# First projections from the input before its RMS norm, with the inverse norm applied to the results, on eight cores

### What is the reference?

```python
D_MODEL, SEQ, CHUNK, RWKV_HEADS, HEAD_DIM = 1024, 512, 64, 16, 64
h    = x * rsqrt(mean(x * x) + 1e-6) * pre_mix_g
proj = h @ w_in                        # q, k, v | r, k, v | low-rank w, a, g | branch gates
z    = z + (z_prev - z) * rwkv_shift   # token shift, of r, k, v and the low-rank columns
w    = exp(-exp(-softplus(-(w0 + tanh(wd) @ w_decay_up)) - 0.5))
a    = sigmoid(a0 + ad @ w_aaa_up)
kk   = k * k_k; kk = kk / max(norm(kk per head), 1e-12)
k    = k * (1 + (a - 1) * k_a)
# per token: S = S * w - (S kk)(kk a)' + v k';  y = S r
A    = sliding_window_attention(q, k, v)      # window of 2 chunks
m    = sigmoid(gA) * (A @ WbA) + sigmoid(gB) * (B @ WbB)
x    = x + rms_norm(m @ w_out)
x    = x + rms_norm(square(relu(rms_norm(x) @ w_up)) @ w_down)
```

### What was edited?

The split into high and low parts reads x as it lands, times the gain `pre_mix` only. The inverse norm is multiplied by VectorE into the result of each slab (`normal`), which writes `nk` or `nv`; what read the PSUM bank reads these. The squares of x are shared between GpSimd and ScalarE, and the matmul that sums them over partitions stands inside slab 1. The slabs have three slots. The multiplications that made the decay, `kp` and `be` are recast: three of them are Identity activations on ScalarE. The own keys and values are 8 matmuls of 256 columns with the tokens as the stationary operand, issued at m = 4, and two matmuls against the identity turn the keys back at m = 5. The low-rank matmuls are cut into 64x64 tiles, and the loops of the scores change order. The first slab's load is issued from ScalarE's queue.

```diff
-    raw = at_kib("raw", [2, KC, P], 10)
-    whi = at_kib("whi", [2, KC, P], 18, F32R)
-    wlo = at_kib("wlo", [2, KC, P], 26, F32R)
+    raw = [at_kib(f"raw{i}", [KC, P], k) for i, k in enumerate((10, 14, 176))]
+    whi = [at_kib(f"whi{i}", [KC, P], k, F32R) for i, k in enumerate((18, 22, 184))]
+    wlo = [at_kib(f"wlo{i}", [KC, P], k, F32R) for i, k in enumerate((26, 30, 188))]
...
+            after(sp, "w_lo", n - 2)
+            sp.dma_start(raw[n % 3][:], win_s[:, :, c0:c0 + P]).then_inc(S(f"w_raw{n % 3}"), 16)
...
-        slab(0, L0)
         slab(1, RK0)
...
+        slab(2, RV0)
...
+                sp.dma_start(kvw[:], win_s[:, :, K0:K0 + 2 * P]).then_inc(S("kvw_in"), 16)
+            if m == 6:
+                sp.wait_ge(S("kv_mm"), 2)
+                sp.wait_ge(S("beta_out"), 16)
...
+        for kc in range(4):
+            if kc % 2 == 0:
+                pool.wait_ge(S(f"x_in{kc // 2}"), 16)
+            TT(sqt[:, kc, :], xs[:, kc, :], xs[:, kc, :], ALU.mult).then_inc(S("p_sq"), 1)
+            if kc > 0:
+                pool.wait_ge(S("p_sq"), 2 * kc)
+                TT(sqs[:, 0, :], sqs[:, 0, :] if kc > 1 else sqt[:, 0, :], sqt[:, kc, :], ALU.add).then_inc(S("p_sq"), 1)
...
+            pool.wait_ge(S("k_sh"), m + 1)
+            pool.wait_ge(S("ka"), m + 1)
+            TT(kpo[:, m, :], tmp["kS"][:, OWN:T], tmp["ka"][:, OWN:T], ALU.mult).then_inc(S("kpo"), 1)
...
-        pe.wait_ge(S("sqs"), KC - 1)
-        mm(bank(7), ones[:], sqs[:], start=True, stop=True).then_inc(S("rms0_mm"), 1)
+        pe.wait_ge(S("w_lo"), 1)
+        for kc in range(KC):
+            pe.wait_ge(S("x_lo"), kc + 1)
+            slab_kc(0, 5, kc)
+        pe.wait_ge(S("w_lo"), 2)
+        for kc in range(KC):
+            if kc == RMS_AT:
+                pe.wait_ge(S("set"), 7)
+                pe.wait_ge(S("sqs"), 4)
+                mm(bank(7), ones[:], sqs[:, 1, :], start=True, stop=True).then_inc(S("rms0_mm"), 1)
+            slab_kc(1, 0, kc)
+        slab_mm(2, 3)
...
+        def own_keys():
+            pe.wait_ge(S("kvw_in"), 16)
+            pe.wait_ge(S("hown"), 2)
+            pe.wait_ge(S("beta_ev"), 1)
+            for kc in range(KC):
+                r = mm(bank(6)[:, 0:2 * P], hown[:, kc, :], kvw[:, kc, :], start=(kc == 0), stop=(kc == KC - 1))
+            r.then_inc(S("kv_mm"), 1)
...
+        def keys_back():
+            pe.wait_ge(S("kv_ev"), 2)
+            for g in range(2):
+                r = mm(bank(6)[:, P * (2 + g):P * (3 + g)],
+                       ktok[:, g].rearrange("p a b -> p (a b)"), ident[:], start=True, stop=True)
+            r.then_inc(S("kv_mm"), 1)
         for m in range(KC):
             pe.wait_ge(S("lora"), 3)
             pe.wait_ge(S("wl_in"), 32)
             after(pe, "tw", m)
-            mm(bank(1), wl[0:64, P * m:P * m + P], tl[0:64, :], start=True, stop=True).then_inc(S("w_mm"), 1)
             after(pe, "ta", m)
-            mm(bank(2), wl[64:128, P * m:P * m + P], tl[64:128, :], start=True, stop=True).then_inc(S("a_mm"), 1)
+            for i in range(2):
+                for e in range(2):
+                    o, rows = 64 * ((e + i) % 2), slice(64 * e, 64 * e + 64)
+                    r = mm(bank(1 + e)[o:o + 64, :], wl[rows, P * m + o:P * m + o + 64], tl[rows, :], start=True, stop=True)
+                    if i == 1:
+                        r.then_inc(S(("w_mm", "a_mm")[e]), 1)
             if m > 0:
                 if m == 4:
                     head_squares(0)
-                pe.wait_ge(S("k_sh"), m)
+                if m == 5:
+                    keys_back()
+                pe.wait_ge(S("nk"), m)
                 slab_mm(1 + 2 * m, 0)
-            if m in (5, 7):
-                spread_norms(m - 5)
-            after(pe, "v_sc", m)
-            after(pe, "v_sh", m)
-            slab_mm(2 + 2 * m, 3)
+                if m in (5, 7):
+                    spread_norms(m - 5)
+                pe.wait_ge(S("nv"), m + 1)
+                slab_mm(2 + 2 * m, 3)
+            if m == 4:
+                own_keys()
         head_squares(1)
-        pe.wait_ge(S("kvw_in"), 16 * 5)
-        pe.wait_ge(S("hown"), 1)
-        pe.wait_ge(S("k_sh"), KC)
-        for g in range(2):
-            for kc in range(KC):
-                r = mm(bank(0)[:, P * g:P * g + P], kvw[:, kc, P * g:P * g + P], hown[:, kc, :], start=(kc == 0),
-                       stop=(kc == KC - 1))
-        for kc in range(KC):
-            r = mm(bank(0)[:, 2 * P:3 * P], hown[:, kc, :], kvw[:, kc, 2 * P:], start=(kc == 0), stop=(kc == KC - 1))
-        r.then_inc(S("kv_mm"), 1)
...
-            for oo in range(2):
-                for mm_ in range(4):
+            for mm_ in range(4):
+                for oo in range(2):
...
+        act.dma_start(raw[0][:], win_s[:, :, L0:L0 + P]).then_inc(S("w_raw0"), 16)
...
+        def x_hi(kc):
+            if kc % 2 == 0:
+                act.wait_ge(S(f"x_in{kc // 2}"), 16)
+            A(r1h[:, kc, :], xs[:, kc, :], ACT.Copy, scale=col("pre_mix", kc)).then_inc(S("x_hi"), 1)
         act.wait_ge(S("par_in"), 16)
-        for i in range(4):
-            act.wait_ge(S(f"x_in{i}"), 16)
-            squares(2 * i, 2 * i + 2)
+        x_hi(0)
+        x_hi(1)
         w_hi(0)
+        for kc in range(2, KC):
+            x_hi(kc)
+        w_hi(1)
+        for kc in range(4, KC):
+            A(sqt[:, kc, :], xs[:, kc, :], ACT.Square).then_inc(S("sq0"), 1)
+        w_hi(2)
...
+        act.wait_ge(S("rms0_mm"), 1)
+        A(rst0[:], bank(7), ACT.Ln, scale=1.0 / D, bias=col(C_EPS, 0)).then_inc(S("rms0_root"), 1)
         act.wait_ge(S("rms0_root"), 2)
-        A(rst0[:], rst0[:], ACT.Ln).then_inc(S("rms0_root"), 1)
-        act.wait_ge(S("rms0_root"), 3)
         A(rst0[:], rst0[:], ACT.Exp, scale=-0.5).then_inc(S("rms0_root"), 1)
...
-        x_hi(0, 2)
-        w_hi(1)
-        x_hi(2, KC)
...
-        w_hi(2)
+        w_hi(3)
+        act.wait_ge(S("nv"), 1)
+        A(tl[:], nv[:], ACT.Copy, scale=par[:, OM_L:OM_L + 1]).then_inc(S("lora"), 1)
...
+            A(tmp["ka"][:], tmp["ta"][:], ACT.Identity, scale=col(H_KA, m), bias=col(OH_KA, m)).then_inc(S("ka"), 1)
+            A(tmp["kb"][:], tmp["ta"][:], ACT.Identity, scale=col(H_KK, m), bias=col(H_KK, m)).then_inc(S("kb"), 1)
...
+                act.wait_ge(S("kv_mm"), 1)
+                A(ktok[:], bank(6)[:, 0:P].rearrange("p (g d) -> p g d", g=2).unsqueeze(2).to_broadcast([P, 2, 2, HD]), ACT.Copy).then_inc(S("kv_ev"), 1)
+                A(vtok[:], bank(6)[:, P:2 * P], ACT.Copy).then_inc(S("kv_ev"), 1)
+            if m == 5:
+                act.wait_ge(S("kv_mm"), 2)
+                A(flat(kd), bank(6)[:, 2 * P:4 * P], ACT.Copy).then_inc(S("kv_ev"), 1)
...
-        def x_scaled(kc):
-            TT(xs[:, kc, :], xs[:, kc, :], rst0[:], M_).then_inc(S("x_sc"), 1)
...
+        def normal(out_, bank_, n):
+            if n == 2:
+                dve.wait_ge(S("lora"), 2)
+            after(dve, *(("k_sh", n // 2) if n % 2 else ("v_sh", n // 2 - 1)))
+            dve.wait_ge(S("slab_mm"), n + 1)
+            TT(out_[:], bank(bank_), rst0[:], M_).then_inc(S("nk" if n % 2 else "nv"), 1)
+        x_lo(0)
+        x_lo(1)
         w_low(0)
-        dve.wait_ge(S("rms0_mm"), 1)
-        dve.wait_ge(S("rms0_root"), 1)
-        TS(rst0[:], bank(7), 1.0 / D, EPS, M_, A_).then_inc(S("rms0_root"), 1)
+        for kc in range(2, KC):
+            x_lo(kc)
+        w_low(1)
+        for i in range(4):
+            dve.wait_ge(S("sq0"), min(i + 2, 4))
+            if i == 0:
+                TT(sqs[:, 1, :], sqt[:, 4, :], sqt[:, 5, :], A_).then_inc(S("sqs"), 1)
+                continue
+            if i == 3:
+                dve.wait_ge(S("p_sq"), 7)
+            dve.wait_ge(S("sqs"), i)
+            TT(sqs[:, 1, :], sqs[:, 1, :], sqt[:, 5 + i, :] if i < 3 else sqs[:, 0, :], A_).then_inc(S("sqs"), 1)
+        w_low(2)
+        dve.wait_ge(S("rms0_root"), 3)
+        normal(nv, 5, 0)
...
+        normal(nk, 0, 1)
+        normal(nv, 3, 2)
...
-            dve.wait_ge(S("tw"), m + 1)
-            TS(t["tw"], t["tw"], -C_DEC, -C_DEC, M_, A_).then_inc(S("ld"), 1)
...
-            STT(t["kS"][:, 1:T], bank(0)[:, 0:T - 1], col("mu_k", m), t["kS"][:, 1:T], M_, A_).then_inc(S("k_sh"), 1)
-            dve.wait_ge(S("ta"), m + 1)
-            after(dve, "kpo", m)
-            TS(t["kp"], t["ta"], col(H_KA, m), col(OH_KA, m), M_, A_).then_inc(S("ka"), 1)
+            STT(t["kS"][:, 1:T], nk[:, 0:T - 1], col("mu_k", m), t["kS"][:, 1:T], M_, A_).then_inc(S("k_sh"), 1)
             dve.wait_ge(S("k_sh"), m + 1)
-            STT(t["be"], t["ta"], 1.0, t["kS"], A_, M_).then_inc(S("aa"), 1)
-            dve.wait_ge(S("ka"), m + 1)
-            TT(t["kp"], t["kS"], t["kp"], M_).then_inc(S("kp"), 1)
-            dve.wait_ge(S("aa"), m + 1)
             dve.wait_ge(S("eWi"), m + 1)
-            if m == 0:
-                dve.wait_ge(S("hown"), 1)
```

(167 more changed lines are left out.)

42 lines of the change are left out of this document (12 added, 30 removed).

### Where does the old version spend its time?

One profiled execution on the slowest core, in us unless ns is written; L12 is line 12 of the kernel. 1 busy time (PEld: TensorE's weight loads), 2 busy tenths in 40 slices (PEclk: granted clock), 3 DMA queues, 4 the chain that ended last, 5 costly groups with the idle time before them and its releaser, 6 DMA issues.

```text
span 501.6 us, 9949 instructions; the slowest of 8 cores (492.8 to 501.6 us)
## 1 busy us (share of the span) xinstructions
PE 429.7 (86%) x4374; PEld 291.0 (58%) x4374; DVE 234.2 (47%) x357; ACT 157.3 (31%) x260; POOL 55.5 (11%) x94
## 2 busy tenths in 40 slices
PE   0398999889999979739999989999987959999674
PEld 0175777667676643338778757899974433443221
DVE  3768667567847999966223212244423150100003
ACT  4636444634441200640320112266520120210001
POOL 8111112100100002650000000011200000000000
PEclk9999999989999989958999977799985988999998
DMA  8836475232007169911472332760039999999970
GB/s 199 183 65 133 129 194 159 58 85 84 0 8 207 23 165 255 271 53 44 129 211 98 103 112 86 223 221 2 3 86 308 308 320 300 312 315 322 313 281 24
DMA packets 61242, 80.19 MB, mean 160 GB/s; under 512 B 7632, under 2 KB 29552, under 8 KB 61200
## 3 DMA queue, kind: packets, MB, share of 16 engines
q1 hardware_dynamic: 58272, 77.31, 53.0%
q10 hardware_dynamic: 2928, 2.26, 2.4%
HBM read 78.22 MB, written 1.05 MB: 158 GB/s over the span
## 4 chain that ended last, share of the span: by engine, by line
PE 64%; DVE 18%; DMA 10%; ACT 4%; issue 3%; SPq 0%; DVEq 0%; ACTq 0%
PE PS L509 17%; PE PS L472 13%; PE PS L671 8%; DMA panel<-w_down 6%; PE PS L524 4%; PE PS L811 3%; PE PS L822 3%; DVE stmp L1314 2%; PE PS L631 2%; PE PS L758 2%; DVE Tt L1290 2%; DVE XX L1333 2%; DMA xs<-xT 2%; DMA raw<-w_in 2%; DVE XS L1317 2%
## 5 line engine op out<-in xcount | busy, mean ns | idle before, releaser
L472 PE MATMUL PS<-r1h,whi 128*128 128x512 f32 x136 | 56.1, 412 | 11.2 <-DVE r1l L1187 6.1
L472 PE MATMUL PS<-r1h,wlo 128*128 128x512 f32 x136 | 54.9, 404 | 0.0
L472 PE MATMUL PS<-r1l,whi 128*128 128x512 f32 x136 | 54.8, 403 | 0.0
L882 ACT ACTIVATE ytmp<-PS 128x512 f32<-128x512 f32 (+2 forms) x25 | 14.6, 584 | 126.9 <-PE PS L509 126.4
L509 PE MATMUL PS<-ring,hown 128*64 128x128 f32 (+3 forms) x252 | 48.3, 419 | 3.3 <-DMA ring<-w_in 3.3
L472 PEld LDWEIGHTS PS<-r1h,whi 128*128 128x128 f32 x136 | 26.7, 196 | 25.9 <-issue 19.6
L509 PE MATMUL PS<-panel,f 128*64 128x512 f32 x128 | 30.1, 601 | 10.0 <-DMA panel<-w_down 10.0
L509 PE MATMUL PS<-panel,hf 128*64 128x512 f32 x128 | 30.4, 621 | 1.7 <-issue 1.7
L524 PEld LDWEIGHTS PS<-fold,ytmp 128*128 128x128 f32 x176 | 23.5, 210 | 11.8 <-issue 9.7
L509 PEld LDWEIGHTS PS<-ring,hown 128*64 128x64 f32 (+1 forms) x252 | 17.6, 139 | 21.6 <-issue 16.0
L472 PEld LDWEIGHTS PS<-r1h,wlo 128*128 128x128 f32 x136 | 26.6, 196 | 5.9
(11 more groups left out here) (235 smaller groups left out, 753.7 us busy)
## 6 DMA issues: line engine op xcount, KB each, us to landing
ring<-w_in SPq DMA_DIRECT2D x32, 512.0 KB, 5.8
panel<-w_up SPq DMA_DIRECT2D x16, 1024.0 KB, 19.0
panel<-w_down SPq DMA_DIRECT2D x16, 1024.0 KB, 17.0
raw<-w_in SPq DMA_DIRECT2D x17, 512.0 KB, 5.2
ring<-w_br SPq DMA_DIRECT2D x8, 512.0 KB, 3.8
panel<-w_br SPq DMA_DIRECT2D x4, 1024.0 KB, 8.4
panel<-w_out SPq DMA_DIRECT2D x4, 1024.0 KB, 13.8
xs<-xT SPq DMA_DIRECT2D x4, 512.0 KB, 8.2
```

What stands on the lines that cost most here:

```text
L472: r = mm(bank(bank_), w[:, n % 2, kc, :], x[:, kc, :], start=(kc == 0 and k == 0), stop=(kc == KC - 1 and k == 2))
L882: A(ytmp[j % 2][0:k, 0:ncol], bank(6 + j % 2)[0:k, 0:ncol], ACT.Copy).then_inc(S("job_ev"), 1)
```

### How long did it take before?

| what | value |
|---|---|
| median of 3 runs (lowest to highest) | 501.52 us (499.81 to 502.69) |
| span of the profiled execution, its slowest core | 501.6 us |
| spans of the 8 cores | 492.8 to 501.6 us |
| TensorE matmul busy | 429.7 us (86%) |
| VectorE, ScalarE, GpSimd busy | 234.2 (47%), 157.3 (31%), 55.5 us (11%) |
| chain that ended last | PE 64%, DVE 18%, DMA 10%, ACT 4%, issue 3% |

### What was predicted before the run?

The prediction took TensorE to bound the kernel where the change acts. From 501.5 us it took 10 for the earlier start and 1.5 for own keys and values, and added 0.5 for the clock: 490.5 us, range 484.5 to 497.

### Faster or slower?

The kernel now needs 1.4% more time.

| kernel | median us (lowest to highest) | ratio to the kernel before, 95% interval |
|---|---|---|
| before | 501.52 (498.91 to 503.77) | 1 |
| changed | 508.9 (507.68 to 514.08) | 1.014 [1.0084, 1.0196] |

Two of the five times of the changed kernel (511.03 and 514.08 us) belong to a slower state of the chip, with a lower clock on one die, and the ratio leaves them out.

What follows compares the result with a forecast made beforehand.

Steps and rivals of the forecast that it cites:

- the norm's chain: At the start, norm, root and scaling of x leave TensorE idle; removed, first slab near 12.5 us, about 11 earlier.
- The first two slabs: Slabs 0 and 1 start as cold as before, x arriving and split at about the slow pace: 10 us.
- both stay under TensorE's pace: Per m (12 us), VectorE's load stays about level and ScalarE's 6 us grow to about 8.5; slab pace holds.
- a lower clock in a denser stretch: In the denser stretch a lower granted clock loses a little; the sum has + 0.5 us.
- the own keys and values: Their matmuls cost 3.8 + 1.9 us before and about 4.2 after, which saves 1.5 us.
- half the streamed columns: Own keys and values: half the streamed columns and two short matmuls make about 4.2 us.
- the cut low-rank matmuls: Low-rank matmuls, cut by the change: effect counted as zero.
- the scores' new order: Score matmuls, reordered by the change: effect counted as zero.
- the later stages move as a block: Behind the slabs, streamed weights wait for buffers that earlier work frees, so later stages start earlier too.
- the strongest way to a slower kernel: In VectorE's fixed order each m waits some 2 us, 16 over eight m; near 506 us; chance of slower 0.05.

Runs made afterwards that it cites:

- at 12.3: The changed kernel with the v result multiplied ahead of the low part of the next weight slab, instead of behind it: 502.05 us, ratio 0.9948.

### Why was the prediction wrong?

The main cause: the change lengthened a ring of hand-overs between ScalarE and VectorE from within TensorE's pace of 12.2 us per m to 13.7 us. The two engines' results were 7 us late from m = 1 on, the ring did not make that good by itself, and TensorE's waits for them, with stretches at half the clock behind these, cost more than the earlier start gave: 508.9 us in place of 501.5. The same work in another order, the v result multiplied before the next weight split and one weight split moved behind the tanh, brought the ring to 11.4 us and the kernel from 1.4% above the kernel before to 2.0% below it.

- The prediction had the norm's chain go and the first slab start near 12.5 us, about 11 us earlier, and it entered 10 us for this in its sum. Right in kind, too large: the first slab started at 13.4 to 16.1 us over the cores, in place of 22.5 to 23.3, so 7.8 us earlier by the medians. The first two slabs, for which it counted 10 us, took 15.7 us. The like point behind the start is the first matmul of the k slab of m = 1: it came at a median of 40.3 us in place of 47.8, so 7.5 us were gained. Part of what was missing is GpSimd's share of the squares: with it moved to ScalarE and VectorE on top of the two reorderings, this point came 2.0 us earlier and the ratio fell from 0.980 to 0.970.
- The prediction said of ScalarE and VectorE that both stay under TensorE's pace, so that the pace of the slabs holds: this is the step that failed. The sums were about right (from 50 to 75 us VectorE was busy 15.8 of 25 us and ScalarE 15.8), but a busy sum does not bound a ring. The two engines run in fixed orders and release each other four times per m: the k multiplication releases seven operations of ScalarE, these a weight split and the v multiplication, that one five more of ScalarE, and these the scan with the shift of v, a weight split and the next k multiplication behind it. The change put on this ring two multiplications of 0.7 us, two Identity activations of 0.8 us in front of the squares, and the decay's activation, and it placed the v multiplication behind a 1.2 us weight split. TensorE then took 13.78 us from the low-rank matmuls of m = 3 to those of m = 4, in place of 12.18, with waits of 0.35 and 0.86 us for the two multiplications; from 79 us on came three long waits: 4.1 us for the squares of the keys, 4.2 for the copies of the own keys and 2.9 for VectorE's multiplication by the inverse norms spread before. From the k slab of m = 1 to the end of the slabs the changed kernel lost 19 us: 7.5 us ahead became 11.5 us behind. Of this 4.8 us are the own keys' matmuls, which stood behind the slabs before.
- For a lower clock in a denser stretch the prediction added 0.5 us, from no row of the profile. The cause was the other way round: the clock fell behind the three long waits. With TensorE idle 4.1 us from 79 us, and 4.2 from 102, the granted clock was 0.5 in the 5 us from 82 and 0.51 in the 5 us from 107, the lower of its two levels (1.2 and not 2.4 GHz), and matmuls of 512 columns then came every 0.43 us and not every 0.23. With the ring at 11.4 us TensorE was busier there and the clock was 1.00 on seven cores of eight.
- The prediction priced the own keys and values at 4.2 us in place of 5.7, by "half the streamed columns" (24 x 128 became 8 x 256 and 2 x 128, three quarters, which fits the 4.2). They took 4.8 us: the eight wide ones 3.6, and the two that turn the keys back 1.2, at the low clock (0.7 with the shorter ring). The last two also waited 4.2 us for ScalarE, which the prediction put at nothing. With both operations reordered that wait is 1.8 us; how the rest divides between the ring's length and the weight split that had stood in front of ScalarE's copies was not taken apart.
- It counted the cut low-rank matmuls and the scores' new order as zero: the low-rank ones were (1.1 us per m in both). The scores' order gave some: one group of matmuls takes 1.10 us in place of 1.59, and the inversions start 1.8 us earlier behind the first score.
- It had the later stages move as a block: nearly so, in the wrong direction. The first score came 7.0 us later, the recurrence 5.7, and the end 7.4.
- As the strongest way to a slower kernel it named waits of 2 us per m from VectorE's fixed order, 16 us in all and 506 us. That is near what happened, at three places and not at eight and through both engines, and 0.05 was too small a chance for it: the order of the diff's instructions was there to be laid out before the forecast.

Not tried: putting the three Identity activations back on VectorE, and leaving the own keys where they were. So how the ring's growth is shared between the added operations and their order is known only from the timeline, while that the order alone is enough to undo it is measured. Why the first turn of the loop starts the lag of 7 us was not taken apart either; with the squares off GpSimd and both operations reordered it was 4.9 us in place of 6.1.

### What carries over to other kernels?

Where two engines with fixed orders hand work to each other more than once per turn, add up the path through the hand-overs, not the busy time of each: an engine busy 63% of the time can still set the pace. Look at idle before: if engine A waits for B and B for A, with no third named, that is the ring; its length is the distance between two instances of the same operation. An operation that feeds the other engine goes ahead of one that is only needed a turn later. And look how late the ring's results are when the loop begins: a ring as long as the turn of the engine that it feeds keeps that lag, and only a shorter one does (from m = 2 to m = 3 the lag grew by 1.0 us at 13.7 us per turn and by 0.2 at 12.3, and it shrank by 0.8 at 11.4).

### What did the runs show of the hardware?

VectorE took about twice as long beside GpSimd for some operations only. With both inputs in SBUF, `r1l` (the low part of x) took 1524 ns beside GpSimd's squares and sums, against 762 with these taken off it, and the scan at 38.19 us took 2.43 us against 1.23 beside GpSimd's product of `hown`, the own tokens' input. Beside GpSimd's selects (19.8 to 29 us) a weight split took 1.30 us against 1.23. The multiplication of a PSUM bank by `rst` at 34.82 us took 0.69 us, its usual time, while GpSimd's first product of `hown` ran (34.32 to 36.22 us). ScalarE's weight split took 1.04 us beside GpSimd's squares (at 9.25 us), and as long at 43.73 us without them.

The Trainium skill, page "SBUF — State Buffer", section "Who interferes with whom", says that a VectorE instruction with two SBUF inputs contends with a GpSimd instruction that reads SBUF, and one with at most one SBUF input outside the 2-port modes does not. The trace agrees in each of these rows: 1524 against 762 ns for the first kind, 0.69 us unchanged for the second.

A wait of 4 us on TensorE cost more than itself: behind the one of 4.1 us the next 48 slab matmuls took 12.6 us (84.9 to 97.5) in place of 11.2 in the kernel before (86.3 to 97.5), and the four matmuls that sum the squares, ahead of them, 1.94 us in place of 1.06.
